# A hybrid decoder layer: the order of products, copies and masks at the end of each recurrence block, and where the last stage makes its diagonals

## The diff under test

In `mix`, the matrix products of the outputs that do not contain U are issued between the substitution steps and go to bank 1 in place of bank 3; the state's products without U come ahead of those with U. The last masked update of `TF` comes ahead of the key operations, and the attention's reciprocal with it. Six of ScalarE's eight softmax scalings are moved between the two pairs of U copies, and the copy of the outputs `yT` is put ahead of the staging of the next block. VectorE's centring of the outputs is put ahead of the two key products, which become a function of their own. In `combine` all 16 diagonals are made at the start, into a tile of 8 pairs in place of 2.

```diff
@@ -673,25 +673,29 @@
                 if first:
                     stage_gate(i + 1, link)
 
+                def normalise(heads):
+                    act.wait_ge(s["lsd"], m + 1)
+                    for h in heads:
+                        act.activation(lg[:, h], lg[:, h], ACT.Copy, scale=ls[:, h:h + 1]).then_inc(s["pn"], 1)
+
                 for part, sides in enumerate(((3, 4), (7, 2))):
+                    if part == 1 and not first:
+                        normalise(range(6))
                     for g in range(2):
                         act.wait_ge(s["U"], 6 * i + 4 * part + g + 1)
                         act.activation(U[HD * part:HD * part + HD, 4 * g:4 * g + 4].rearrange("p h k -> p (h k)"),
                                        bank[sides[g]][HD * part:HD * part + HD, 0:4 * HD], ACT.Copy).then_inc(s["Uc"], 1)
                 if prep:
-                    stage_attention(i + 1, link)
                     key_norm(i + 1)
                 if not first:
-
-                    act.wait_ge(s["lsd"], m + 1)
-                    for h in range(HEADS):
-                        act.activation(lg[:, h], lg[:, h], ACT.Copy, scale=ls[:, h:h + 1]).then_inc(s["pn"], 1)
+                    normalise(range(6, HEADS))
+                    act.wait_ge(s["Y"], m + 1)
+                    act.activation(yT, wide_ps(1), ACT.Copy).then_inc(s["Yc"], 1)
                 if prep:
+                    stage_attention(i + 1, link)
                     stage_v(i + 1)
                 if first:
                     return link.n
-                act.wait_ge(s["Y"], m + 1)
-                act.activation(yT, wide_ps(3), ACT.Copy).then_inc(s["Yc"], 1)
 
                 for n in range(4):
                     act.wait_ge(s["tp"], 6 * m + n + 1)
@@ -782,6 +786,7 @@
                 link.add(v.tensor_tensor(kp[:, :, :], kp[:, :, :], cols(CH_RK, j, 4), ALU.mult))
                 link(v.tensor_tensor(th[:, :, :], th[:, :, :], kk[:, :, :], ALU.mult))
 
+            def key_products(j):
                 v.wait_ge(s["exp"], 4 * j + 4)
                 v.tensor_tensor(bt[:, :, :], th[:, :, :], em[:, :, :], ALU.mult).then_inc(s["bk"], 1)
                 v.tensor_tensor(kt[:, :, :], kp[:, :, :], em[:, :, :], ALU.mult).then_inc(s["bk"], 1)
@@ -829,6 +834,11 @@
                 if not first:
                     v.wait_ge(s["lgt"], HEADS * m + HEADS)
                     link.add(v.tensor_reduce(mx[:, 0:4], lg[:, 0:4], AX.X, ALU.max))
+
+                def centre():
+                    v.wait_ge(s["sums"], 4 * m + 1)
+                    v.scalar_tensor_tensor(yT, wide_ps(5), -1.0 / HD, yT, ALU.mult, ALU.add).then_inc(s["yc"], 1)
+
                 def beside(l):
                     if l == 1 and not first:
                         link(v.tensor_reduce(mx[:, 4:8], lg[:, 4:8], AX.X, ALU.max))
@@ -845,8 +855,6 @@
                             link.add(v.tensor_scalar(tmp[:, p], cs[:, p], cs[:, p, P // 2 - 1:P // 2], None, ALU.subtract))
                         link.join()
                         v.tensor_tensor(lw[:, :, :], tmp[:, :, :], lw[:, :, :], ALU.subtract).then_inc(s["csd"], 1)
-                    if l == 4 and prep:
-                        keys(i + 1, link)
 
                 for l in range(PASSES_0 if first else PASSES):
                     if l < PASSES - 1:
@@ -860,27 +868,29 @@
                     beside(l)
                 if first:
                     beside(3)
-                    beside(4)
                 else:
                     v.wait_ge(s["yy"], products(m) + 2 * PASSES - 1)
                     v.wait_ge(s["x1c"], marks(m, PASSES))
                     apart(v)
                     v.copy_predicated(TF[:, :, :].rearrange("p (a e) c -> p a e c", e=2), mask4(2 * len(LEVELS)), split_ps(slice(0, P))).then_inc(s["tinit"], 1)
+                    v.wait_ge(s["pe"], (HEADS + 1) * (m + 1))
+                    link(v.tensor_tensor(ls, ls, es, ALU.add))
+                    v.reciprocal(ls, ls).then_inc(s["lsd"], 1)
+                if prep:
+                    keys(i + 1, link)
 
                 v.wait_ge(s["Wc"], 2 * i + 2)
                 for g in range(2):
                     v.wait_ge(s["U"], 6 * i + 2 + g + 1)
                     w2 = W[HD:P, 4 * g:4 * g + 4]
                     v.tensor_tensor(w2, w2, bank[5 + g][HD:P, 0:4 * HD].rearrange("p (h k) -> p h k", k=HD), ALU.add).then_inc(s["Xs"], 1)
-                if not first:
-
-                    v.wait_ge(s["pe"], (HEADS + 1) * (m + 1))
-                    link(v.tensor_tensor(ls, ls, es, ALU.add))
-                    v.reciprocal(ls, ls).then_inc(s["lsd"], 1)
                 if prep:
                     key_norm(i + 1)
+                    factors(i + 1, link)
+                if not first:
+                    centre()
                 if prep:
-                    factors(i + 1, link)
+                    key_products(i + 1)
 
                 v.wait_ge(s["S"], i + 1)
                 if prep:
@@ -894,8 +904,6 @@
                     logits(i + 1)
                     return link.n
 
-                v.wait_ge(s["sums"], 4 * m + 1)
-                v.scalar_tensor_tensor(yT, wide_ps(5), -1.0 / HD, yT, ALU.mult, ALU.add).then_inc(s["yc"], 1)
                 v.wait_ge(s["Sn"], i + 1)
                 link(v.tensor_tensor(S[:, :, :], S[:, :, :], elast.unsqueeze(2).broadcast_to([P, PAIRS, HD]), ALU.mult))
                 if prep:
@@ -926,6 +934,7 @@
             keys(0, link)
             key_norm(0)
             factors(0, link)
+            key_products(0)
             reads(0)
             start_state(0, link)
             base = link.n
@@ -1115,25 +1124,27 @@
                     small(3 + g, upper_rows, upper_rows, g, lambda h: TF[upper_rows, h], lambda h: W[upper_rows, h])
                 if prep:
                     key_sums(i + 1)
+                o = lambda h: wide_ps(1)[hp(h), h // 2]
+                for h in () if first else range(HEADS):
+                    pe.matmul(o(h), S0[hp(h), h // 2], ar[hp(h), h // 2, 1], start=(h < 2), stop=False)
                 for g in range(2):
                     pe.wait_ge(s["Uc"], 4 * i + g + 1)
                     small(5 + g, upper_rows, lower_rows, g, lambda h: mats[upper_rows, h, 0, 0, lower_rows], lambda h: U[upper_rows, h])
+                for h in () if first else range(HEADS):
+                    pe.matmul(o(h), rvtok[:, h // 2, hp(h)], mats[:, h, 1, 1], start=False, stop=False)
                 for g in range(2):
                     pe.wait_ge(s["Xs"], 2 * i + g + 1)
                     small(7 if g == 0 else 2, lower_rows, lower_rows, g, lambda h: TF[lower_rows, h], lambda h: W[lower_rows, h])
+                news = lambda h: bank[4][hp(h), HD * (h // 2):HD * (h // 2) + HD]
+                for h in range(HEADS):
+                    pe.matmul(news(h), ktok[:, h // 2, hp(h)], rvtok[:, h // 2, hp(h)], start=(h < 2), stop=False)
                 pe.wait_ge(s["Uc"], 4 * i + 4)
                 for h in () if first else range(HEADS):
-                    pe.matmul(wide_ps(3)[hp(h), h // 2], S0[hp(h), h // 2], ar[hp(h), h // 2, 1], start=(h < 2), stop=False)
-                for h in () if first else range(HEADS):
-                    o = wide_ps(3)[hp(h), h // 2]
-                    pe.matmul(o, U[:, h], mats[:, h, 0, 1], start=False, stop=False)
-                    last = pe.matmul(o, rvtok[:, h // 2, hp(h)], mats[:, h, 1, 1], start=False, stop=(h >= HEADS - 2))
+                    last = pe.matmul(o(h), U[:, h], mats[:, h, 0, 1], start=False, stop=(h >= HEADS - 2))
                 if not first:
                     last.then_inc(s["Y"], 1)
                 for h in range(HEADS):
-                    o = bank[4][hp(h), HD * (h // 2):HD * (h // 2) + HD]
-                    pe.matmul(o, btok[:, h // 2, hp(h)], U[:, h], start=True, stop=False)
-                    last = pe.matmul(o, ktok[:, h // 2, hp(h)], rvtok[:, h // 2, hp(h)], start=False, stop=True)
+                    last = pe.matmul(news(h), btok[:, h // 2, hp(h)], U[:, h], start=False, stop=(h >= HEADS - 2))
                 last.then_inc(s["S"], 1)
                 if prep:
                     key_norms(i + 1)
@@ -1944,7 +1955,7 @@
         ident, h = t["ident"], t["h1_sb"]
         g = sb("g_final", [P, D])
         ya = [[sb(f"y{n}_{k}", [P, D]) for k in range(TOPK)] for n in range(NB)]
-        diag = sb("diag", [P, 2, TOPK, P])
+        diag = sb("diag", [P, NB, TOPK, P])
         o = sb("o_c", [P, 2, D])
         sq = sb("sq_c", [P, D])
         sc = sb("sc_c", [P, 2, 2])
@@ -1986,7 +1997,7 @@
                 for hf in range(2):
                     c = slice(hf * 512, hf * 512 + 512)
                     for k in range(TOPK):
-                        last = pe.matmul(ps_y[:, n % 2, c], diag[:, n % 2, k], ya[n][k][:, c], start=(k == 0), stop=(k == TOPK - 1))
+                        last = pe.matmul(ps_y[:, n % 2, c], diag[:, n, k], ya[n][k][:, c], start=(k == 0), stop=(k == TOPK - 1))
```

(11 more changed lines are left out.)

## What the kernel has to compute

```python
def rwkv7_time_mix(c, ...):               # 8 heads of 64; c holds the projected columns
    ...
    def step(S, inp):
        r_t, w_t, k_t, v_t, a_t, b_t = inp
        sa = jnp.einsum('bhij,bhj->bhi', S, a_t)
        S = S * w_t[:, :, None, :] + sa[..., None] * b_t[:, :, None, :] + v_t[..., None] * k_t[:, :, None, :]
        return S, jnp.einsum('bhij,bhj->bhi', S, r_t)
    ...
    _, y = lax.scan(step, S0, (to_t(r), to_t(decay), to_t(k), to_t(v), to_t(-kk), to_t(kk * a)))
    mu = jnp.mean(y, axis=-1, keepdims=True)
    var = jnp.mean(jnp.square(y - mu), axis=-1, keepdims=True)
    y = ((y - mu) * lax.rsqrt(var + LN_X_EPS)).reshape(B, T, RWKV_DIM)
    y = y * ln_x_g + ln_x_b
    bonus = jnp.sum(r * k * r_k, axis=-1, keepdims=True) * v
    return (y + bonus.reshape(B, T, RWKV_DIM)) * g

def reference(x, ...):
    ...                                   # 16 meta tokens ahead of 1024, D_MODEL 1024
    cols = rmsnorm(h, norm_mix_g[l]) @ w_in[l]
    att_out = sliding_window_attention(q, k, v, attn_sinks[l]) @ w_o_attn[l]
    rwkv_out = rwkv7_time_mix(rwkv_c, ...) @ w_o_rwkv[l]
    h = h + (gates[:, :, 0] * att_out + gates[:, :, 1] * rwkv_out) @ w_out[l]
    h = h + hierarchical_moe(rmsnorm(h, norm_ffn_g[l]), ...)   # 32 experts, 2 of each token
    return rmsnorm(h, norm_final_g)[:, N_META:]
```

## The kernel as it stood

| | before |
|---|---|
| median of 3 runs | 1706.53 us (1702.66 to 1709.05) |
| profiled execution, its own time | 1708.37 us |
| span of the profile | 1706.5 us, mean granted clock 0.928 |
| PE busy | 1470.1 us (86%), 11918 matmuls |
| DVE busy | 674.6 us (40%) |
| ACT busy | 541.5 us (32%) |
| POOL busy | 71.1 us (4%) |
| block of `mix` from 683 to 744 us | PE 48.23, DVE 37.05, ACT 33.27 us of 61; granted clock 0.92 |
| combine, 1640 to 1706 us | PE 36.83, DVE 30.47, ACT 20.75 us of 66; granted clock 0.83 |

### One profiled run, no edit

The page is one execution under the profiler, slowest core; times in us unless marked ns, Lnnn a source line. Parts: engine busy times, 40 slices in busy tenths (PEclk is TensorE's granted clock), DMA queues, the critical chain, the costliest instruction groups (busy, mean ns, idle before and its releaser), DMA issues. The chain is left out here.

```text
span 1706.5 us, 30130 instructions
## 1 busy us (share of the span) xinstructions
PE 1470.1 (86%) x11918; PEld 1109.7 (65%) x11918; DVE 674.6 (40%) x1401; ACT 541.5 (32%) x1114; POOL 71.1 (4%) x94
## 2 busy tenths in 40 slices
PE   2899999999856888777888878989949999999966
PEld 2799999888645666665676667868834545454522
DVE  3423332111056566557647545445532111111116
ACT  6211111111133654564554453214411111111104
POOL 0000000000001100100100100000110000000011
PEclk9899999999967899899879898999959999999989
DMA  3311111322103254055146305524459999999955
GB/s 126 69 37 49 49 46 47 98 98 98 58 28 77 52 127 110 19 125 126 38 90 144 82 2 185 209 68 162 184 213 420 372 366 361 371 373 362 368 208 241
DMA packets 230987, 266.98 MB, mean 156 GB/s; under 512 B 147553, under 2 KB 193249, under 8 KB 217585
## 3 DMA queue, kind: packets, MB, share of 16 engines
q1 hardware_dynamic: 226288, 248.86, 44.1%
q0 software_dynamic: 4608, 16.78, 2.5%
HBM read 185.92 MB, written 79.69 MB: 156 GB/s over the span
## 5 line engine op out<-in xcount | busy, mean ns | idle before, releaser
L343 PE MATMUL proj_ps<-xh,wh 128*128 128x348 f32 (+1 forms) x736 | 256.1, 348 | 7.9 <-DVE wl L399 7.9
L343 PE MATMUL proj_ps<-xh,wl 128*128 128x348 f32 (+1 forms) x736 | 256.2, 348 | 0.0
L343 PE MATMUL proj_ps<-xl,wh 128*128 128x348 f32 (+1 forms) x736 | 256.1, 348 | 0.0
L1774 PE MATMUL hh_ps<-w_gu,xT 128*128 128x512 f32 x512 | 227.9, 598 | 3.3 <-DMA w_gu<-in_e_up 3.3
L1774 PEld LDWEIGHTS hh_ps<-w_gu,xT 128*128 128x128 f32 x512 | 96.0, 193 | 112.7 <-issue 108.8
L399 DVE TENSOR_TENSOR wl<-w_in_sb,wh 128x1024 fp32r<-128x1024 f32 x36 | 44.0, 1226 | 293.5 <-ACT wh L361 293.5
L343 PEld LDWEIGHTS proj_ps<-xh,wh 128*128 128x128 f32 x736 | 139.1, 189 | 19.5 <-DVE wl L399 8.3
L343 PEld LDWEIGHTS proj_ps<-xh,wl 128*128 128x128 f32 x736 | 139.2, 189 | 11.3
L343 PEld LDWEIGHTS proj_ps<-xl,wh 128*128 128x128 f32 x736 | 139.3, 189 | 10.8
L1791 PE MATMUL y_ps<-w_dn,hT 128*128 128x512 f32 x256 | 115.2, 593 | 1.2 <-DVE y L1915 1.2
L1905 DVE SCALAR_TENSOR_TENSOR sg_e<-sg_e,hh_ps 128x256 f32<-128x256 f32 x32 | 13.5, 421 | 193.8 <-ACT sg_e L1836 193.7
(11 more groups left out here) (327 smaller groups left out, 2432.7 us busy)
## 6 DMA issues: line engine op xcount, KB each, us to landing
w_gu<-in_e_gate SPq DMA_DIRECT2D x32, 1024.0 KB, 7.0
w_gu<-in_e_up SPq DMA_DIRECT2D x32, 1024.0 KB, 10.0
w_dn<-in_e_down SPq DMA_DIRECT2D x32, 1024.0 KB, 12.6
x_slots<-cT SPq DMA_DIRECT2D x48, 512.0 KB, 6.9
w_in_sb<-in_w_in SPq DMA_DIRECT2D x36, 512.0 KB, 4.0
xr<-x_slots SPq DMA_DIRECT2D x32, 512.0 KB, 13.6
y_rows<-y SPq DMA_DIRECT2D x32, 512.0 KB, 13.1
bias<-in_c_bias SPq DMA_DIRECT2D x8, 1088.0 KB, 5.9
```

What stands on the lines that cost most here:

```text
L343: last = pe.matmul(ps[:, u, g, 0:width], a[:, u, k], b[:, k, at:at + width], start=(k == 0 and a is wh and b is xh), stop=(k == KD - 1 and ...
L1774: last = pe.matmul(ps_h[:, u % 2].rearrange("p a f -> p (a f)"), xT[:, u % 2, k], w[:, u, :, k], start=(k == 0), stop=(k == KD - 1))
```

## Timing with the edit

The edit saved 1.1% of the run time.

The changed kernel took 1687.0 us (median of 5 runs, 1684.82 to 1693.67), the kernel before 1706.38 us (median of 5, 1702.66 to 1709.05). The ratio is 0.9894, with a 95% interval of 0.9869 to 0.9919. The profiled execution spans 1685.2 us against 1706.5, at a mean granted clock of 0.931 against 0.928.

A forecast was written before the change was run, and what follows sets the result against it. The prediction took TensorE to bound most of the span, with waits in each block of mix; 1706.5 us less 22 in mix and 3 in combine gave about 1681 us, range 1671 to 1693.

The forecast's parts named there:

- The waits of a block and where they end: In mix, TensorE waits 2.06, 0.47, 2.52 and 1.44 us per block; how much earlier the square's sum starts decides.
- The early mask brings nothing, since the key sums wait for the keys: In mix, the first substitution starts about 1.1 us sooner, but the key sums stay near 695.2 us.
- The products without U go into waits of some 1.3 us, and the state is ready 1.4 us sooner: In mix, work from behind the substitution fills its waits of some 1.3 us; new state about 1.4 us sooner.
- way to slower: In mix, half-clock products delay the substitution, scalings delay U's copies: about 1 us a block, near 1712 us; slower 0.02.
- The output copy 3.3 us sooner, then VectorE binds, the sum of squares 2.8 us sooner: In mix, output copy at about 705 us; VectorE then binds, moving the square's sum from 713.15 to near 710.3 us.
- 2.8 us in each of 7 blocks and as much in the last, 22 us: In mix, the sum of squares' 2.8 us gain over 7 full blocks and about as much in the last: 22 us.
- Combine gives 3 us: In combine, TensorE's 4.3 us wait for diagonals goes, VectorE's sums and norms set the pace: 3 us gained.

## Looking back

### Why the prediction came out as it did

Two marks of a block are used below: its first substitution, TensorE's first product with `TF`, and its sum of squares, TensorE's product over the squares of the centred outputs. TensorE's waits ahead of the latter are for the last masked update of `TF`, for a copy of U, for the output copy and for the square.

The main cause of the gain is the new order on ScalarE together with VectorE's centring. The output copy no longer stands behind staging and eight scalings, which takes away 11.5 us of the 14.3 us that TensorE waited for it. With ScalarE's order and the centring put back the kernel took 1719.6 us, about 14 us more than the 1705.6 us of the kernel before on the same chip; with the centring alone put back it took 1700.5 us, in place of 1687.0. This order alone is not the whole gain, though: with TensorE's order of products put back the kernel took 1697.8 us, 0.5% under the kernel before. The products' order is worth about 0.6% more (0.9952 to 0.9894), but only on top; without the other it is a loss.

- **The waits of a block and where they end.** The prediction named four waits ahead of the sum of squares and said that the time of that sum decides, as TensorE runs nearly without a gap behind it. In the changed kernel most of the gain did come ahead of it: 12.5 of 18.2 us gained in mix lie between the first substitution and that sum in blocks 1 to 7, and 1.6 us behind it. But TensorE does not run nearly without a gap behind it. From 713.1 us to the next first substitution, 42.4 us, TensorE was busy for 34.3 us and idle for 8.1. And this part is not of fixed length: with ScalarE's order and the centring put back it was 15.2 us shorter in total than in the kernel before, while the part ahead of the sum was 24.1 us longer.
- **The early mask brings nothing, since the key sums wait for the keys.** Right: the wait for TF fell from 11.7 to 9.1 us in total, and that for the keys rose from 1.2 to 6.1. With the keys put back ahead of the mask the kernel was no slower (1680.2 us).
- **The products without U go into waits of some 1.3 us, and the state is ready 1.4 us sooner.** Between the substitution steps the trace before shows one wait, of 0.47 us, not 1.3. The state's last product still came sooner, in a block at a granted clock of 0.90: it ended 11.3 us behind the last doubling pass in place of 13.6. But the moved products, and the wait for the keys ahead of them, delay the lower half of U, and with it ScalarE: over blocks 1 to 7 the last U copy ends 8.5 to 10.7 us behind the first substitution, in place of 5.4 to 6.7. With ScalarE's old order this costs more than it gives. The prediction counted that delay only in its way to slower.
- **The output copy 3.3 us sooner, then VectorE binds, the sum of squares 2.8 us sooner.** In the block that the prediction took, the two came 3.6 and 3.3 us sooner. A part of this is the clock: TensorE's stretch from the first substitution to the sum of squares was granted 0.82 before and 0.90 after. That VectorE binds is half right. It did so before the change already (ScalarE idled 10.0 us for it ahead of the squares), and after it in four blocks of eight (2.4 us); in the others ScalarE's own copies ended last, by 0.25 us in the block that was read. VectorE has no slack, as the 1700.5 us with the centring alone put back show.
- **2.8 us in each of 7 blocks and as much in the last, 22 us.** This is the term that was mis-sized. Blocks 1 to 7, each from its first substitution to the next, gained 14.1 us (12.5 and 1.6), 2.0 us a block, and the last 2.6: 16.7 us for the 22. The prediction took one block for all, but the part up to the sum of squares gained between 0.2 and 3.8 us from block to block. Of its 12.5 us, 8.1 are idle time of TensorE and 4.4 busy time for the same products. The spread goes with the clock: the granted clock was 0.90 in the blocks that gained 2.4 and 3.8 us, and 0.66 and 0.73 in those that gained 0.2. The Trainium skill, in "TensorE: Matmul & The Clock Gate", Part 1, says that the array's default is the halved clock and that activity releases it. The traces agree as far as they show the halved clock and the full one: 16 products of the substitution's stretch (64x64 weights, 128 columns) took 1.97 us in the kernel before, at a granted clock of 0.50 behind a wait of 0.47 us, and the same form of product in the middle of the doubling passes 1.04 us at 1.00. Why blocks with the same instructions were granted different clocks they don't show.
- **Combine gives 3 us.** It gave 1.8. TensorE's 4.3 us of waiting for diagonals went, but VectorE sets the pace and takes a sum every 4.1 us in place of 4.4: the tile's two diagonals (0.48 us) left its queue, and its waits for ScalarE's root and for its own results stayed (0.24, 0.27 and 0.35 or 0.64 us in a step).

Together this is 16.7 us in the eight blocks, 1.5 in block 0, which the prediction had left out, 1.8 in combine and 1.3 in code that wasn't changed: the 21.3 us between the spans. The medians differ by 19.4 us, 25 was forecast. That the two lie so near is in part luck, since 2.8 us of what was measured are block 0 and unchanged code.

Left open: why the clock stays up in some blocks and falls in others with the same instructions. No run here held it fixed, so what share of the 10 us between the changed kernel and the one with the products put back is waiting and what is clock is not settled.

### What to carry to other kernels

On engines that run in order, look at what each operation on the path stands behind, not only at what it waits for: here a copy of 0.6 us stood behind about 8 us of staging and scalings that nobody needed yet. Work moved into a wait of one engine delays whatever another engine takes from behind it, so price the move at the receiver too, and make the two reorderings together: here the kernel with the move but without the other reordering was 14 us slower than before, and beside the other reordering the move gave 10 us. When a step is brought forward, look at the next instruction of the same queue: if that one waits for what was pushed back, the gain is gone.

### What the runs showed of the hardware

One and the same sequence of small products took 16.6 us at a granted clock of 0.90 and 20.2 us at 0.66 in different blocks of one execution; in the variant with the keys ahead of the mask it took 14.3 us at 1.00 and 18.1 us at 0.72. This goes with how far the runs of one kernel lie apart: that variant ran from 1671.51 us (mean clock 0.940) to 1692.83 us (0.926), 1.3% apart.

Behind a long wait TensorE's products could take almost twice as long. In the variant with the centring alone put back, the eight small products of the sum of squares took 1.87 us in blocks 2 to 7, behind waits of 3.17 to 4.03 us, against 1.05 us behind 1.44 us in the kernel before; in the block that was read, what follows the wait took 2.7 us more than the same products after the change (11.6 us at 0.75, 8.9 us at 1.00). In the variant with ScalarE's old order the sum over the outputs took 2.07 us behind a wait of 3.98 us, and 1.13 us behind the 2.52 us in the kernel before. The length of the wait alone does not decide it: the last block of that variant had 2.08 us behind a wait of only 2.49 us, and block 1 of the one with the centring put back 1.05 us behind 3.17 us.
